# Constant matmuls on TensorE ahead of its waits in the last dense part of a streaming encoder layer

## The edit

In the part s = 3 PE runs 12 matmuls of a 128x128 identity with 512 columns of constants into the bank that the unit has claimed, before it waits for that unit's input. This is done ahead of each `t1`, `t2` and `pt` and ahead of the first `dn` of the last group. The unit's own work then starts the bank anew, so nothing of the constants is left. For this the claim goes ahead of the wait.

```diff
+            def keep_busy(b):
+
+                if s == 3:
+                    for _ in range(12):
+                        pe.matmul(PS[:, b, :], IDENT, C16[:, 0:512], start=True, stop=True)
+
...
             elif kind in ("t1", "t2"):
                 job = ({"t1": "l1T", "t2": "l2T"}[kind], s, li)
+                b = claim(ring_, *job)
+                keep_busy(b)
                 pe.wait_ge(*after("xbn", *job))
-                b = claim(ring_, *job)
                 transposes(b, XB[xb_slot[job]], 8, rows).then_inc(*full_mark(*job))
...
             elif kind == "pt":
+                b = claim(ring_, "pT", s, li)
+                keep_busy(b)
                 pe.wait_ge(*after("pbf", s, li, 0))
                 pe.wait_ge(*after("pbf", s, li, 1))
-                b = claim(ring_, "pT", s, li)
                 transposes(b, PBF[order_of(s).index(li) % 2], 8, rows).then_inc(*full_mark("pT", s, li))
...
                 lo, hi = ((0, 8), (8, 16), (16, 22))[k]
-                pe.wait_ge(*after("ht", s, hi - 1))
                 b = claim(ring_, *job)
                 pe.wait_ge(*w_ready(s, "dn", cbk, k))
+                if k == 2 and cbk == li == 0:
+                    keep_busy(b)
+                pe.wait_ge(*after("ht", s, hi - 1))
```

## The computation

```python
mix = jnp.concatenate([ro, so], axis=-1) @ w_o
x = layer_norm(DN_ALPHA * x + mix, ln1_g, ln1_b)
x = layer_norm(DN_ALPHA * x + memory_attention(x, mem_k, mem_v, w_q_mem, w_o_mem), ln2_g, ln2_b)
f, conv_state = conv_ffn(x, conv_past, w_up, conv_w, conv_b, w_down)
x = layer_norm(DN_ALPHA * x + f, ln3_g, ln3_b)
```

## Baseline

| | before |
|---|---|
| time, median of 3 runs | 2368.56 us |
| the profiled execution's own time | 2362.1 us |
| its span (slowest core) | 2360.6 us |
| spans of the 8 cores | 2349.9 to 2360.6 us |
| mean granted PE clock of the 8 cores | 0.887 to 0.893 |
| PE busy | 1852.7 us (78%) |
| ACT busy | 1435.4 us (61%) |
| DVE busy | 1363.2 us (58%) |

### Profiler output for the unedited kernel

The page is one execution under the profiler, slowest core; times in us unless marked ns, Lnnn a source line. Parts: engine busy times, 40 slices in busy tenths (PEclk is TensorE's granted clock), DMA queues, the critical chain, the costliest instruction groups (busy, mean ns, idle before and its releaser), DMA issues.

```text
span 2360.6 us, 39064 instructions; the slowest of 8 cores (2349.9 to 2360.6 us)
## 1 busy us (share of the span) xinstructions
PE 1852.7 (78%) x10495; PEld 855.5 (36%) x10676; DVE 1363.2 (58%) x2885; ACT 1435.4 (61%) x2296; POOL 212.5 (9%) x224
## 2 busy tenths in 40 slices
PE   5998576788777587777877888898888788866795
PEld 2554243444334233333332343333334333323342
DVE  2332575455565345685657646766645666574686
ACT  1222242255566476676766788998688898833462
POOL 1000000000000000021111000211000111100131
PEclk9999787789897798898988899999898999987897
DMA  9898572011112554345534411322330221241332
GB/s 164 190 232 210 104 123 48 19 40 42 40 35 49 170 101 108 92 94 126 137 76 125 143 39 56 108 72 81 125 99 1 90 90 56 79 154 61 111 142 80
DMA packets 60816, 230.82 MB, mean 98 GB/s; under 512 B 7152, under 2 KB 25152, under 8 KB 43584
## 3 DMA queue, kind: packets, MB, share of 16 engines
q0 software_dynamic: 18704, 87.41, 19.8%
q1 hardware_dynamic: 37552, 138.79, 17.0%
q10 hardware_dynamic: 4352, 2.10, 0.3%
HBM read 223.79 MB, written 59.64 MB: 120 GB/s over the span
## 4 chain that ended last, share of the span: by engine, by line
PE 46%; DVE 15%; ACT 14%; issue 14%; DMA 9%; DVEq 1%; ACTq 1%; POOL 1%; SPq 0%; POOLq 0%
PE PS L895 9%; PE PS L506 7%; PE PS L993 6%; ACT ARENA L1178 4%; PE PS L854 4%; PE PS L887 4%; PE PS L838 3%; PE PS L858 3%; ACT ARENA L1174 2%; PE PS L873 2%; DMA ARENA<-xmt 2%; ACT ARENA L1343 1%; PE PS L841 1%; DVE ARENA L1816 1%; DVE ARENA L1710 1%
## 5 line engine op out<-in xcount | busy, mean ns | idle before, releaser
L895 PE MATMUL PS<-ARENA 128*128 128x512 bf16 (+1 forms) x2037 | 427.0, 362 | 69.6 <-DVE ARENA L1780 45.6
L1174 ACT ACTIVATE ARENA<-PS 128x1024 f32<-128x1024 f32 (+4 forms) x333 | 299.8, 900 | 153.2 <-PE PS L841 85.9
L1272 ACT ACTIVATE ARENA<-PS 128x1024 bf16<-128x1024 f32 (+3 forms) x320 | 287.5, 898 | 67.5 <-PE PS L858 58.5
L1178 ACT ACTIVATE ARENA<-ARENA 128x1024 bf16<-128x1024 f32 (+4 forms) x333 | 310.3, 932 | 1.3
L506 PE MATMUL PS<-ARENA 128*128 128x512 bf16 (+1 forms) x1055 | 268.0, 408 | 38.3 <-DVE ARENA L1368 12.5
L895 PEld LDWEIGHTS PS<-ARENA 128*128 128x128 bf16 x2080 | 188.3, 102 | 287.5 <-issue 116.1
L1680 DVE TENSOR_TENSOR ARENA<-ARENA 128x1024 bf16<-128x1024 bf16 (+3 forms) x288 | 175.3, 609 | 123.1 <-ACT ARENA L1178 86.0
L1333 ACT ACTIVATE ARENA<-PS,CONVP 128x512 f32<-128x512 f32 (+1 forms) x220 | 151.6, 699 | 112.5 <-PE PS L895 93.3
L993 PE MATMUL PS<-ARENA 128*128 128x512 bf16 (+1 forms) x732 | 185.7, 400 | 28.8 <-DVE ARENA L1816 27.8
L838 PE MATMUL PS<-ARENA,KT 64*128 64x512 bf16 (+3 forms) x640 | 161.8, 372 | 54.7 <-ACT ARENA L1272 53.5
L854 PE MATMUL PS<-ARENA,C 128*128 128x512 bf16 (+3 forms) x603 | 174.9, 369 | 18.7 <-ACT ARENA L1178 13.0
(11 more groups left out here) (192 smaller groups left out, 2246.6 us busy)
## 6 DMA issues: line engine op xcount, KB each, us to landing
ARENA<-w_up SPq DMA_DIRECT2D x30, 1024.0 KB, 5.8
ARENA<-lnp POOLq DMA_DIRECT2D x24, 512.0 KB, 7.3
ARENA<-w_dn SPq DMA_DIRECT2D x12, 1024.0 KB, 6.0
ARENA<-w_up POOLq DMA_DIRECT2D x10, 1024.0 KB, 10.3
w_up<-ARENA SPq DMA_DIRECT2D x10, 1024.0 KB, 6.4
xur<-ARENA SPq DMA_DIRECT2D x8, 1024.0 KB, 16.3
ARENA<-xur SPq DMA_DIRECT2D x8, 1024.0 KB, 6.1
ARENA<-xo POOLq DMA_DIRECT2D x16, 512.0 KB, 7.4
```

Source lines behind the costliest of these rows:

```text
L895: ins = pe.matmul(PS[:, b, 0:n], wslot(*wkey)[:, kc, fc * 128:(fc + 1) * 128], XT[:, kc, c0:c0 + n], start=kc == 0, stop=kc == 7)
L1174: act.activation(out=EXPZ_of(z, rows), in_=z, func=AF.Exp, scale=0.125).then_inc(*mark("expz", *key))
L1178: act.activation(out=sp, in_=EXPZ_of(z, rows), func=AF.Ln, bias=1.0, scale=1.0).then_inc(*mark("sp", *key))
L1272: act.activation(out=ATT[it["x"]][:, :, it["q0"]:512], in_=z_of(it), func=AF.Exp, scale=0.125).then_inc(*read_mark("z", *it["job"]))
```

## Forecast, written ahead of the run

The prediction took the last dense part as a chain through PE, DVE and ACT, with PE's clock falling after idle. It set 7 us given back against 7.8 lost: 2368 us, range 2360 to 2377.

## Timing with the edit

Run time stayed within half a per cent, down by 0.39%.

The kernel with the bursts took 2359.8 us in the median of its runs, against 2370.17 us for the kernel before on the same chip. The ratio is 0.9961 with a 95% interval of 0.9948 to 0.9973, so it is faster by 9.2 us (6.4 to 12.3 us, the interval times 2370 us). The first time of the kernel before was 2368.56 us.

The account below looks back on a forecast made before the run.

Parts of the forecast that it names:

- 7 us given back: Whole last part: time regained by PE holding full clock, the gains other than the last down projection counted at two thirds.
- What bounds the part: Last dense part: a chain through PE, DVE and ACT with PE idle in it, restarting at the lower clock.
- The bursts ahead of the softmax transposes on the path: Four bursts delay the values' matmuls the next projection waits for: 2.6 us twice, 2.5 together for the first two, 7.8 lost.
- The query block: Query block of the last part: 16.80 us against 13.8 at full clock, 3.0 us to gain, counted at two thirds.
- The last down projection: Last down projection: about 2.5 us from full clock, but its burst leaves 4.4 us idle and probably does not hold it.
- The bursts ahead of the LayerNorm 2 transposes fall into a wait: Bursts ahead of the first two fall into output projection waits, 3.70 us, the last into idle time; no loss counted.
- two thirds of 1.9 twice and 1: Attention stretch: 1.9 us for each of two projections at full clock, 1 for small attention matmuls, counted at two thirds.
- the 1 us counted for the up projection: Start of the up projection: about 1.5 us from full clock, counted at two thirds.

## Looking back

### Why the kernel got faster, and why the prediction had no change

The main cause is PE's clock in the attention and projection stretch of the last part. Before, PE idled 3.2 to 4.2 us ahead of each memory output projection after the first, and each of the last two then ran 16 matmuls in 5.30 us, part of it at 1.2 GHz. With the bursts the idle is 0 to 1.8 us and every one of them takes 3.4 to 3.6 us at a granted clock of 1.00. Those rows are of core 4, and the last two projections took 5.25 to 5.30 us on all cores before and 3.61 to 3.62 after. From the first of these projections to the first up projection the time fell from 44.06 to 39.72 us in the median of the cores. With the claims moved and no constant matmul issued it was 44.5 us, and with the bursts ahead of both the softmax and the LayerNorm 2 transposes taken out it was 44.8 us. So the 4.3 us come from these two groups of bursts and from no other part of the edit. From the up projection to the last down projection the time went from 118.9 to 117.2 us, but it was 117.8 us with no constant matmul at all, and cores of one kernel differ there by 5 us: what a start at full clock is worth is not shown beyond 0.6 us. The last part as a whole is 5.8 us shorter (269.2 to 263.4 us) in one profiled execution each. The timed gain is 9.2 us (6.4 to 12.3); the part of it beyond the trace's 5.8 us wasn't located. One rival stands there untested: the claims moved ahead of the waits in the earlier dense parts too. The last part began at 2085.6 us before and at 2081.8 to 2084.8 us in the six kernels with moved claims, medians of the cores of one execution each. The cores of one kernel lie 9 to 17 us apart at that point, so this neither shows such a gain nor excludes it.

The page "TensorE: Matmul & The Clock Gate" of the Trainium skill (Part 1, What's actually happening) puts it that "the default state is throttled, and activity releases the throttle"; the trace agrees, with 5.30 us for a projection after 3.7 us of idle time and 3.6 us for the same work right after a burst and its transposes.

The prediction said 2368 us with a range of 2360 to 2377, no change that matters, from 7 us given back against 7.8 lost. The result is within 2%, as it said, but the kernel is faster by more than the interval, and one side of the sum was wrong. Point by point:

- **What bounds the part, right.** It read the last part as a chain through PE, DVE and ACT with idle PE time and a falling clock, and it expected a projection at full clock to gain 1.9 us. The stretch from the third to the fourth took 9.87 us and takes 8.19, a gain of 1.7. The stretch from the second to the third gained only 0.4 (10.79 to 10.41), as a burst stands in its way, and from the fourth to the up projection 2.3 (14.30 to 12.01).
- **The bursts ahead of the softmax transposes on the path, 7.8 us lost: the step that failed.** (2.6 twice and 2.5 are 7.7.) It took the values' matmuls to be what the next projection waits for. Measured, first to second projection takes 9.10 us before and 9.11 with a burst between them, and 9.23 with that burst taken out again. The stretch from the first scores to the first projection, which holds the other two whose overrun was put at 2.5 us, went from 14.5 to 14.6 us, and to 14.3 with those bursts taken out. The second to the third, which holds the fourth such burst, takes 9.10 us when only the burst of LayerNorm 2 is taken out of it, no more than the first to the second. So the four cost about 0.3 us in all. The reason is ACT's order. ACT copies the transposed rows and the values out of PSUM, and its instructions ahead of these copies are those of LayerNorm 2 of the tile before (the first is L1056, which reads the result of DVE's L1699). In the rows below ACT idles over 3 us for DVE at L1056, and the copies come behind it. This is the timeline of all engines of the kernel before, core 4:

```profile
2167.04 0.61 PE L499 MATMUL PS<-C,ARENA 128*128 128x128 bf16 x8
...
2167.49 1.06 PE L968 MATMUL PS<-ARENA 128*128 128x128 bf16 x16
...
2169.50 0.21 DVE L1699 BATCH_NORM_AGGREGATE SMALL<-SMALL 128x2 f32<-128x12 f32 x1
2169.81 0.29 ACT L1056 ACTIVATE SMALL<-SMALL,CF 128x1 f32<-128x1 f32 x1 [3.15 <-DVE SMALL L1699]
...
2170.34 2.00 ACT L1035 ACTIVATE ARENA<-PS 128x1024 bf16<-128x1024 bf16 x3
```

  And the kernel after, core 4, with 12 constant matmuls ahead of the same transposes:

```profile
2153.45 2.75 PE L887 MATMUL PS<-C 128*128 128x512 bf16 x12
...
2156.04 0.61 PE L499 MATMUL PS<-C,ARENA 128*128 128x128 bf16 x8
2156.21 0.29 ACT L1066 ACTIVATE SMALL<-SMALL,CF 128x1 f32<-128x1 f32 x1 [3.36 <-DVE SMALL L1709]
...
2156.48 1.06 PE L976 MATMUL PS<-ARENA 128*128 128x128 bf16 x16
...
2156.74 2.00 ACT L1045 ACTIVATE ARENA<-PS 128x1024 bf16<-128x1024 bf16 x3
```

  Before, the transposes were done at 2167.65, and ACT began to copy at 2170.34, when LayerNorm had let it go: 2.7 us of room. The burst of 2.6 us fills just that, with the transposes done at 2156.65 and the copies begun at 2156.74. "No idle ahead of the unit" was true of PE and said nothing of what the unit's reader waited for. The Trainium skill, page "TensorE: Matmul & The Clock Gate" (Architectural detail), calls ACT and DVE strict FIFO; these rows agree, as ACT idled 3.15 us ahead of L1056, the transposed rows were there from 2167.65 on, and their copy still came behind it.
- **The query block, 3.0 us counted at two thirds: not there.** From the query block to the scores it took 17.3 us before and 17.4 after. The 16.80 us for the block are core 4's; on the others it was 15.4 to 16.3, so 3.0 us was also the largest of eight. The 12 matmuls ahead of the fourth LayerNorm 1 transposes ran at once and ended 2 us before the rows came; with the transposes and a further 1.5 us of idle time behind them, the clock fell as the block began, 0.50 in its first full window of 2 us. With 20 matmuls there it took 15.1 us, 2.3 less.
- **The last down projection, 2.5 us at a low chance: right to doubt it.** From its start to the end it took 34.5 us before and after. The burst left 4.1 us of idle time and the clock fell on its first matmuls. With 28 matmuls it took 32.0 us: the term was sized right and the burst was too short for it.
- **The bursts ahead of the LayerNorm 2 transposes fall into a wait: right but for one.** With them taken out, the stretch from the second to the third projection is 9.10 us, and 10.41 with them, so that one costs 1.3 us, which the prediction put at nothing. Those behind the third projection give 2.2 us (14.2 to 12.0 us from the fourth to the up projection).

So the losses were about 1.6 us, most of them at another burst than the forecast's, and not 7.8. The attention stretch gained 4.3 us, its losses already taken off; the prediction counted two thirds of 1.9 twice and 1, some 3.2 us. The 2 us counted for the query block did not come, and of the 1 us counted for the up projection at most 0.6 is shown. With the 1.3 us that the one costly burst takes put back, the gains are 5.6 us and up to 0.6 more, near the predicted 7, and that is partly luck. The time moved down because the loss forecast at the softmax transposes was not there. 2359.8 us lies 0.2 us below the low end of the range.

### What to carry to other kernels

Whether work fits into a wait is read from the reader of its result, not from the idle time just ahead of it. Here PE had none ahead of the transposes, and ACT still left 2.7 us of room. A burst that is to hold the clock has to end where the input arrives: 12 matmuls that ran at once and left 3 to 4 us of near-idle time gave nothing, while 20 and 28 gave 2.3 and 2.5 us. And one burst per idle stretch was enough here. Ahead of the third projection stand two, and with either of them alone that projection took 3.4 to 3.6 us on all cores, while the one of LayerNorm 2 cost 1.3 us. Leaving out that one alone would bring the stretch of 39.7 us to about 38.4, an estimate from these figures; it was not run.

### What the runs showed of the hardware that was not expected

The eight transposes ahead of the query block did not hold the clock. In the kernel after, core 4, PE was idle 1.95 us, ran them for 0.61 us, was idle 1.51 us, and the clock fell to 0.50 in the next window. With 20 constant matmuls in place of 12, which cut the first idle stretch to 0.23 us, it stayed at 1.00 through the same transposes and an idle time of 1.48 us. No run here puts ordinary matmuls in place of the transposes, so whether their kind or their shortness matters stays open.

The moment at which the clock falls moves from core to core: in the same kernel before, from the last down projection to the end it took 33.3 us on one core and 34.6 on another. In the kernel with the longer bursts, where the clock didn't fall, the 8 cores lay within 0.12 us.
